# Twelve of the 31 taps of a depthwise convolution moved from TensorE to VectorE

**Profile.** One profiled execution on the slowest core, in us unless ns is written; L12 is line 12 of the kernel. 1 busy time (PEld: TensorE's weight loads), 2 busy tenths in 40 slices (PEclk: granted clock), 3 DMA queues, 4 the chain that ended last, 5 costly groups with the idle time before them and its releaser, 6 DMA issues.

```text
span 2096.4 us, 24416 instructions; the slowest of 8 cores (2090.6 to 2096.4 us)
## 1 busy us (share of the span) xinstructions
PE 1959.1 (93%) x9664; PEld 943.5 (45%) x9664; DVE 537.4 (26%) x703; ACT 289.9 (14%) x400; POOL 228.8 (11%) x228
## 2 busy tenths in 40 slices
PE   2299999999999999989999999999999999999897
PEld 1255554555444444434444444444444444444443
DVE  4100000312111111113241441423414314235315
ACT  4101112111111111003300000000000000003314
POOL 2212210112011111100000000000000000000234
PEclk9999999999999999999999999999999999999998
DMA  9721112243435444764252542624526426222253
GB/s 245 145 41 29 23 31 40 41 71 61 81 64 88 68 83 81 140 156 76 61 96 41 106 81 41 121 46 76 91 40 111 79 42 121 41 46 46 61 91 161
DMA packets 15743, 165.59 MB, mean 79 GB/s; under 512 B 1776, under 2 KB 2928, under 8 KB 3440
## 3 DMA queue, kind: packets, MB, share of 16 engines
q0 software_dynamic: 10224, 133.17, 36.6%
q1 hardware_dynamic: 5408, 30.86, 4.4%
HBM read 288.80 MB, written 8.39 MB: 142 GB/s over the span
## 4 chain that ended last, share of the span: by engine, by line
PE 89%; DMA 5%; DVE 2%; another core or an unknown queue 1%; issue 1%; ACT 1%; SPq 0%; POOL 0%; DVEq 0%; ACTq 0%; POOLq 0%
PE bank L357 87%; DMA big<-x_ext 4%; PE bank L590 1%; PE bank L591 1%; ACT big L445 1%; DVE big L422 1%; PE bank L438 0%; DVE big L793 0%; DVE big L802 0%; DVE big L554 0%; DMA out<-big 0%; SPq L713 0%; SPq L383 0%; DVE big L760 0%
## 5 line engine op out<-in xcount | busy, mean ns | idle before, releaser
L357 PE MATMUL bank<-big 128*128 128x512 bf16 (+1 forms) x9184 | 1894.2, 369 | 28.1 <-DVE big L793 13.1
L357 PEld LDWEIGHTS bank<-big 128*128 128x128 bf16 x9184 | 898.6, 98 | 1018.4 <-issue 46.7
L802 DVE TENSOR_TENSOR big<-big,bank 128x512 f32<-128x512 f32 x352 | 241.8, 688 | 74.1 <-PE bank L357 63.8
L793 DVE TENSOR_TENSOR big<-bank,big 128x512 bf16<-128x512 f32 x88 | 60.9, 692 | 551.4 <-PE bank L357 551.4
L788 ACT ACTIVATE big<-bank 128x512 f32<-128x512 f32 x88 | 52.5, 597 | 837.5 <-PE bank L357 837.5
L326 POOL DMA_DIRECT2D big<-wflat x71 | 39.5, 556 | 1058.3 <-PE bank L357 1058.3
L410 ACT ACTIVATE big<-big 128x2048 bf16<-128x2048 f32 (+1 forms) x33 | 63.0, 1908 | 145.7 <-DVE big L756 100.1
L422 DVE SCALAR_TENSOR_TENSOR big<-big 128x2048 bf16<-128x2048 f32 (+2 forms) x33 | 77.4, 2347 | 16.9 <-POOL big L415 16.0
L438 PE MATMUL bank<-big 128*128 128x128 bf16 x384 | 36.6, 263 | 46.0 <-ACT big L445 35.4
L705 POOL TENSOR_TENSOR big<-big 128x512 bf16<-128x512 f32 x32 | 40.3, 1261 | 286.2 <-DVE big L700 286.2
L544 POOL TENSOR_TENSOR big<-big 128x3968 bf16<-128x3968 bf16 x8 | 54.5, 6815 | 142.6 <-PE bank L357 132.3
(11 more groups left out here) (53 smaller groups left out, 268.4 us busy)
## 6 DMA issues: line engine op xcount, KB each, us to landing
big<-wflat POOLq DMA_DIRECT2D x51, 2048.0 KB, 16.5
big<-wflat POOLq DMA_DIRECT2D x16, 1536.0 KB, 13.4
big<-x_ext SPq DMA_DIRECT2D x16, 1024.0 KB, 23.0
out<-big SPq DMA_DIRECT2D x8, 1024.0 KB, 3.9
big<-gains SPq DMA_DIRECT2D x4, 1024.0 KB, 16.5
big<-p_c SPq DMA_DIRECT2D x1, 1024.0 KB, 80.5
big<-wflat POOLq DMA_DIRECT2D x4, 256.0 KB, 5.0
big<-x_ext SPq DMA_DIRECT2D x1, 256.0 KB, 3.7
```

The source lines that it names most:

```text
L357: r = e.matmul(out_ap, lhsT=l, rhs=rh, start=(i == 0), stop=(i == n - 1))
L793: P.op("dve", lambda e, b=bu, sl=sl, f3=f3, cc=cc, ts_=ts_: e.tensor_tensor(out=f3[:, cc, ts_], in0=banks[b][:, :], in1=sl.ap, op=ALU.mult ...
L802: P.op("dve", lambda e, b=b, t=t, n=n: e.tensor_tensor(out=h[:, t, n * 512:(n + 1) * 512], in0=h[:, t, n * 512:(n + 1) * 512], in1=banks[b ...
```

**Starting point.**

| | before |
|---|---|
| time, median of 3 (lowest to highest) | 2098.48 us (2096.8 to 2099.02) |
| profiled execution: time, span of the slowest core | 2098.31 us, 2096.4 us |
| spans of the 8 cores | 2090.6 to 2096.4 us |
| TensorE busy | 1959.1 us (93%) |
| VectorE busy | 537.4 us (26%) |
| ScalarE busy | 289.9 us (14%) |
| GpSimd busy | 228.8 us (11%) |
| TensorE in the chain that ended last | 89% |
| 300 to 340 us: granted clock, elsewhere in the loop | 0.96, 1.00 |

**Computes.**

```python
bv, bg = jnp.split(b_glu[i], 2)
u = (glu_v + bv) * jax.nn.sigmoid(glu_g + bg)
v = causal_depthwise_conv(u, conf_dw_w[i]) + conf_dw_b[i]   # 31 taps
v = jax.nn.silu(layernorm(v, conf_ln_g[i], conf_ln_b[i]))   # over the channels
y_b = jnp.einsum("bsc,cd->bsd", v, w_pw_b[i]) + b_pw_b[i]
```

**Modification.** Taps 0 to 11 (`KD = 12`) are computed on VectorE: one multiplication into a f32 accumulator `acc1` of 1,024 columns, then eleven multiply-adds onto it, each reading `ub` shifted by its tap. Taps 12 to 30 stay on TensorE, 19 matmuls for each half. The two evictions into `vpre` move from ScalarE to VectorE, where they add the bank, the bias and `acc1`. GpSimd builds 19 diagonals for each chunk in place of 31, `sg` has one buffer in place of two, and `acc1` has one.

```diff
-    sgb_ = [Scr(0, 4224), Scr(4608, 4224)]
-    ub_ = [Scr(9216, 2112, BF16), Scr(11776, 2112, BF16)]
-    dg_ = [Scr(14336, 7936, BF16), Scr(22528, 7936, BF16)]
+    KD = 12
+    NPE = 31 - KD
+    sg1 = Scr(0, 4224)
+    ub_ = [Scr(4608, 2112, BF16), Scr(7168, 2112, BF16)]
+    dg_ = [Scr(9728, NPE * 256, BF16), Scr(9728 + 5120, NPE * 256, BF16)]
+    acc1 = Scr(19968, 4096)
...
     for j in range(NJ):
...
+        cbanks = []
         for tt in range(2):
             b = next_bank()
+            cbanks.append(b)
             base = HALO + tt * 512 - 30
-            mm_group(banks[b][:, :], [(d3[:, k, :], ub.ap[:, base + k:base + k + 512]) for k in range(31)],
+            mm_group(banks[b][:, :], [(d3[:, k - KD, :], ub.ap[:, base + k:base + k + 512]) for k in range(KD, 31)],
                      reads=dg.bufs + ub.bufs, writes=[PB[b]])
-            P.op("act", lambda e, b=b, j=j, tt=tt: e.activation(out=vpre[:, j, tt * 512:(tt + 1) * 512], in_=banks[b][:, :],
-                                                               func=AF.Identity, bias=prm[:, P_DWB + j:P_DWB + j + 1]),
-                 reads=[PB[b], B_PRM], writes=[B_VPRE] + xs_guard("vpre"))
+        for k in range(KD):
+            src = ub.ap[:, HALO - 30 + k:HALO - 30 + k + T]
+            wk = prm[:, P_CW + j * 31 + k:P_CW + j * 31 + k + 1]
+            if k == 0:
+                P.op("dve", lambda e, src=src, wk=wk: e.tensor_scalar(out=acc1.ap, in0=src, scalar1=wk, scalar2=None, op0=ALU.mult),
+                     reads=ub.bufs + [B_PRM], writes=acc1.bufs)
+            else:
+                P.op("dve", lambda e, src=src, wk=wk: e.scalar_tensor_tensor(out=acc1.ap, in0=src, scalar=wk, in1=acc1.ap,
+                                                                           op0=ALU.mult, op1=ALU.add),
+                     reads=ub.bufs + [B_PRM] + acc1.bufs, writes=acc1.bufs)
+        for tt in range(2):
+            b = cbanks[tt]
+            P.op("dve", lambda e, b=b, j=j, tt=tt: e.scalar_tensor_tensor(
+                out=vpre[:, j, tt * 512:(tt + 1) * 512], in0=banks[b][:, :], scalar=prm[:, P_DWB + j:P_DWB + j + 1],
+                in1=acc1.ap[:, tt * 512:(tt + 1) * 512], op0=ALU.add, op1=ALU.add),
+                reads=[PB[b], B_PRM] + acc1.bufs, writes=[B_VPRE] + xs_guard("vpre"))
```

More of the change, by code:

```diff
@@ L539, in build @@
     for j in range(NJ):
[L540 to L543, removed]
+        sg, ub, dg = sg1, ub_[j % 2], dg_[j % 2]
+        d3 = dg.ap.rearrange("p (k c) -> p k c", k=NPE)
+        id3 = ident.unsqueeze(1).to_broadcast([128, NPE, 128])
+        cw3 = prm[:, P_CW + j * 31 + KD:P_CW + (j + 1) * 31].unsqueeze(2).to_broadcast([128, NPE, 128])
         P.op("pool", lambda e, d3=d3, cw3=cw3, id3=id3: e.tensor_tensor(out=d3, in0=id3, in1=cw3, op=ALU.mult),
```

**Predicted.** TensorE was taken to set the pace in the changed loop, with VectorE nearly idle. Seven chunks saving 5.25 us give 36.8 us, less 3 us for the eighth: 34 us less, 2064.5 us; predicted 2065 us, between 2057 and 2085.

**After the run.** The kernel now needs 0.57% less time.

| | before | after |
|---|---|---|
| time, median | 2098.93 us | 2086.59 us |
| ratio, 95% interval | | 0.9943, 0.9932 to 0.9953 |
| span of the slowest core in the profile | 2096.4 us | 2083.7 us |
| start of the first conv to the start of the last (seven chunks) | 112.57 to 314.91: 202.34 us | 112.65 to 300.55: 187.90 us |
| start of the last conv to the first matmul of the statistics | 314.91 to 331.00: 16.09 us | 300.55 to 319.54: 18.99 us |

The kernel is faster by 12 us, where 34 us were forecast. Both stretches of the loop are in the table: the seven chunks gave 14.4 us and the last took back 2.9 us, which leaves 11.5 us. So nearly all of it lies in this loop, and the question is where the rest of the expected 36.8 us went.

A forecast was written before the change was run, and what follows sets the result against it.

The forecast's parts named there:

- the expected 36.8 us: In the conv loop, seven chunks each save 5.25 us of TensorE time, together 36.8 us.
- What TensorE saves: In each chunk's conv, 24 of 62 matmuls go, at 0.219 us each: 5.25 us less, conv 8.3 us.
- What VectorE needs: From the conv's start, twelve taps of 1.226 us, 13 gaps of 0.11, two evictions of 0.692: 17.5 us a chunk.
- When the bank is wanted and when it comes: First conv bank of six: next chunk's second gv group wants it at 17.9 us, VectorE frees it at about 16.8.
- The way to the other side: Taps cost double, VectorE needs 32 us a chunk, TensorE waits 14 us in seven; about 2180 us, slower chance 0.08.
- The last chunk: Eighth chunk: statistics wait for all of vpre, ready 17.5 us after the conv's start instead of 14.4, 3 us later.
- the full gain forecast: Whole kernel: 34 us less, 2064.5 us, predicted as 2065 us; faster given a chance of 0.89.

The follow-up runs named there:

- 6.61 us of fills: Against the changed kernel, GpSimd fills the diagonal tiles with zeros three times instead of multiplying to build them; 2060.67 us in one execution.

**Why the prediction was wrong.**

**The main cause.** The change gave 12 us in place of 34 us because GpSimd's multiplication that builds the diagonals for a later chunk stops one VectorE tap in each of six chunks, 5.09 us in place of 1.28 us. The conv's PSUM bank comes free that much later, TensorE waits 2.8 us for it six times (16.6 us), and in three of the six chunks the matmuls behind the wait run for a while at 1.2 GHz (4.4 us). With the 1.0 us that the broken run of matmuls costs, this is the 21.9 us by which seven chunks exceed seven undisturbed ones. With the same build moved behind the last tap the kernel took 2063.33 us, a ratio of 0.9853 to the kernel before, where the change has 0.9943; with the build done twice it took 2115.22 us, where the kernel before took 2094.75 us on the same chip.

**What TensorE saves: right.** The forecast was 5.25 us a chunk for 24 matmuls fewer. From the start of one conv to the start of the next it was 28.90 us before and 23.71 us after in the one such gap that has no build, so 5.19 us.

**What VectorE needs: right where nothing disturbs it, in part by luck.** The forecast was 17.5 us a chunk, priced from a f32 instruction of 1.226 us and gaps of 0.11 us. The last chunk took 17.73 us (300.40 to 318.13): a tap takes 1.284 us, and the first tap, a plain multiplication, only 0.75 us. Eleven taps that are 0.06 us longer than priced (0.64 us) and one that is 0.48 us shorter nearly cancel.

**When the bank is wanted and when it comes: right, then overrun.** The forecast had the first conv bank wanted 17.9 us after the conv's start and free at 16.8 us. It was wanted at 17.93 us (133.33 - 2.75 - 112.65), and in a chunk without a build (the last two have nothing left to build) it was free at 16.7 us. With a build it was free only after 20.5 us. This is the step that failed: "That holds, with about one microsecond to spare." The spare time was worked out as if VectorE ran alone, and the sum had no term for GpSimd or for the clock. That the build would fall into the middle of the taps could be read from the kernel before, where it starts as the conv's 62 matmuls end (they start at 141.47 and take 13.57 us):

```profile
155.20 6.81 POOL L544 TENSOR_TENSOR big<-big 128x3968 bf16<-128x3968 bf16 x1 [13.57 <-PE bank L357]
```

**The way to the other side: the right cause at the wrong size.** The prediction named "GpSimd building its diagonals meanwhile" as something that might double every tap, 14 us of waiting a chunk, and gave the slower side a chance of 0.08. The hold-up is no factor on every tap. It lasts about as long as GpSimd's instruction, once: 3.8 us against a build of 4.5 us. That size could have been had from the line above, where the build of 31 diagonals takes 6.81 us; 19 of them make an estimate of 4.2 us. Against a spare time of one microsecond this gives waits of about 3 us in six chunks, and not a rare case but every chunk with a build.

The Trainium skill, page "SBUF — State Buffer", section "Who interferes with whom", states that a VectorE instruction with two SBUF inputs contends with a GpSimd instruction that reads SBUF, not with one that only writes it. The traces agree: 5.09 us for a tap beside the multiplication, at most 1.287 us beside 6.61 us of fills. The Trainium skill, the same page, section "Summary: rules for kernel authors", adds that the second one to issue is fully blocked until the first finishes. The traces agree nearly: the tap under way when the build begins keeps its 1.29 us, and the next one ends 1.09 us after the build, where a tap held until then would need its whole 1.28 us.

**The last chunk: right.** The forecast was a loss of 3 us, since the statistics wait for all of `vpre`; it is 18.99 - 16.09 = 2.90 us.

**How the delay reaches TensorE.** In this loop the rotation of six banks is the only way of any size. With the two conv groups on banks of their own, and every held-up tap as long as before, the ratio to the kernel before was 0.9848: the full gain forecast (2065 of 2098.48 us is 0.984).

**What stays open.** The clock fell after three of six waits of nearly the same length. That it goes with the waits is shown, since the granted clock of every core was 1.00 over the loop when the conv groups had banks of their own and no such wait was left; why it follows one such wait and not the next isn't. All eight cores alternate in this way after waits of 2.73 to 2.81 us, five of them slow after the second, fourth and sixth and three after the first, third and fifth, so the length of the wait alone does not decide it. That GpSimd's reads are what stops the tap rests on one contrast, a multiplication against a fill, which differ in more than their reads.

**What to carry to other kernels.**

Before work moves to VectorE, look at what GpSimd does in the same microseconds and what releases it. Here a GpSimd multiplication that was harmless beside an idle VectorE stopped a VectorE instruction until about its own end, so the price was about one GpSimd instruction for each build and not a percentage of every tap. Compare that price with the spare time until the result or the buffer is wanted; here 3.8 us met about one. Two small edits were remedies: let GpSimd wait until the long run of VectorE is done, so that it meets only a short instruction with time to spare, or give the late consumer a buffer that nobody wants soon.

**What the runs showed of the hardware that was not expected.**

- In the run with the build moved behind the taps, a 32-column VectorE multiplication with both inputs in SBUF, 0.19 us by itself, took 1.66 us when it came up during GpSimd's multiplication and ended 0.05 us behind it: the hold-up does not shrink with the VectorE instruction.
- Two SBUF inputs are not needed for a hold-up. In the same run the first tap, a multiplication of one SBUF input by a constant for each partition, 0.75 us by itself, took 1.53 us when it came up 0.97 us before the end of a build; with the build done twice one took 2.41 us. The multiplication that reads one PSUM bank and one SBUF buffer kept its 0.58 us beside the same build (second of these lines).

```profile
130.69 4.25 POOL L548 TENSOR_TENSOR big<-big 128x2432 bf16<-128x2432 bf16 x1
...
130.88 0.58 DVE L558 SCALAR_TENSOR_TENSOR big<-bank,big 128x352 bf16<-128x352 f32 x1
...
133.97 1.53 DVE L578 TENSOR_SCALAR big<-big 128x1024 f32<-128x1024 bf16 x1 [0.18 <-DVE big L558]
```

- Waits of 2.75 to 2.80 us on TensorE were followed by a granted clock of 0.76 to 0.78 over about 6.5 us in every second chunk, and by 1.00 in the others (the slowest core); with the build done twice, waits of 6.5 to 8.2 us were followed by slow matmuls all six times. With the build moved behind the taps, one wait of 2.3 to 2.5 us was followed by it on two of the eight cores (24.38 us for matmuls that took 22.70 us in the other chunks) and not on the six others. Waits of 1.01 to 1.34 us, once a chunk, were not followed by it.
- A multiply-add of 1,024 columns with one bf16 and one f32 input took 1.284 us, with two f32 inputs 1.226 us; the multiplication of a bf16 input by a constant for each partition took 0.75 us.
